# The output layer of the forgetting attention, divided into an upper half over six input tiles, a lower half, and two small end chunks

**Profiler page.** How to read it: one execution, slowest core, us unless ns; L and a number is a source line. 1 busy time by engine, 2 the same in 40 slices (tenths; PEclk the granted TensorE clock), 3 DMA queues, 4 the chain that set the end, 5 groups by cost and what they waited for, 6 DMA issues and landing times.

```text
span 1826.1 us, 25514 instructions
## 1 busy us (share of the span) xinstructions
PE 1689.8 (93%) x9800; PEld 1338.4 (73%) x9800; DVE 1075.1 (59%) x1667; ACT 713.0 (39%) x1075; POOL 91.2 (5%) x130
## 2 busy tenths in 40 slices
PE   4969987999999989999879999999989999888997
PEld 2758766888888767777557888888777777665786
DVE  7799576666466665655546454355664563646343
ACT  4422323332233334444434332333436664545331
POOL 0062110000000000000000000000000000000000
PEclk9979998999999989999989999999989999999998
DMA  8331563334533343433121222322311211211131
GB/s 336 100 90 48 172 216 119 138 132 156 186 134 134 119 160 139 144 124 108 61 71 68 100 89 86 115 92 69 116 70 69 70 70 49 73 52 49 57 125 46
DMA packets 48533, 198.79 MB, mean 109 GB/s; under 512 B 8080, under 2 KB 13040, under 8 KB 34880
## 3 DMA queue, kind: packets, MB, share of 16 engines
q1 hardware_dynamic: 35776, 154.52, 24.5%
q0 software_dynamic: 12672, 43.10, 7.1%
HBM read 192.71 MB, written 4.23 MB: 108 GB/s over the span
## 4 chain that ended last, share of the span: by engine, by line
PE 74%; DVE 9%; issue 6%; ACT 5%; DMA 4%; SPq 1%; POOL 0%; DVEq 0%; ACTq 0%; POOLq 0%
PE ps L489 22%; PE ps L490 21%; PE ps L491 21%; ACT w_hi L927 3%; DMA adaw<-in_ada_w 3%; DVE w_lo L1380 2%; PE ps L580 2%; PE ps L593 2%; PE ps L605 2%; DMA raw<-in_weights 1%; PE ps L750 1%; ACT pw L1030 1%; DVE adaw L1399 1%; PE ps L727 1%; ACT sq L1021 0%
## 5 line engine op out<-in xcount | busy, mean ns | idle before, releaser
L489 PE MATMUL ps<-xn_hi,w_lo 128*128 128x512 f32 x1264 | 511.0, 404 | 24.6 <-DVE xn_lo L1511 11.8
L490 PE MATMUL ps<-xn_lo,w_hi 128*128 128x512 f32 x1264 | 497.8, 394 | 0.0
L491 PE MATMUL ps<-xn_hi,w_hi 128*128 128x512 f32 x1264 | 497.7, 394 | 0.0
L1380 DVE TENSOR_TENSOR w_lo<-raw,w_hi 128x2048 fp32r<-128x2048 f32 (+1 forms) x145 | 311.8, 2151 | 236.7 <-ACT w_hi L927 236.5
L927 ACT ACTIVATE w_hi<-raw 128x2048 fp32r<-128x2048 f32 (+1 forms) x145 | 260.1, 1793 | 139.1 <-PE ps L491 136.6
L489 PEld LDWEIGHTS ps<-xn_hi,w_lo 128*128 128x128 f32 x1264 | 240.9, 191 | 84.6 <-issue 24.2
L491 PEld LDWEIGHTS ps<-xn_hi,w_hi 128*128 128x128 f32 x1264 | 240.5, 190 | 52.0
L490 PEld LDWEIGHTS ps<-xn_lo,w_hi 128*128 128x128 f32 x1264 | 241.2, 191 | 46.4
L489 PE MATMUL ps<-act_hi,w_lo 128*128 128x512 f32 x352 | 139.7, 397 | 3.0 <-DVE w_lo L1380 3.0
L490 PE MATMUL ps<-act_lo,w_hi 128*128 128x512 f32 x352 | 139.2, 396 | 0.0
L491 PE MATMUL ps<-act_hi,w_hi 128*128 128x512 f32 x352 | 139.2, 395 | 0.0
(11 more groups left out here) (375 smaller groups left out, 2407.4 us busy)
## 6 DMA issues: line engine op xcount, KB each, us to landing
raw<-in_weights SPq DMA_DIRECT2D x97, 1024.0 KB, 4.9
adaw<-in_ada_w POOLq DMA_DIRECT2D x80, 512.0 KB, 4.7
raw<-in_weights SPq DMA_DIRECT2D x16, 768.0 KB, 4.2
raw<-in_weights SPq DMA_DIRECT2D x16, 640.0 KB, 3.9
ada<-in_ada_k SPq DMA_DIRECT2D x8, 1024.0 KB, 17.8
fbias<-f_dram SPq DMA_DIRECT2D x16, 256.0 KB, 4.1
raw<-in_weights SPq DMA_DIRECT2D x8, 512.0 KB, 3.5
h<-in_xT SPq DMA_DIRECT2D x1, 2048.0 KB, 10.5
```

Source lines behind the costliest of these rows:

```text
L489: pe.matmul(bank, lo_w, hi_x, start=start, stop=False)
L490: pe.matmul(bank, hi_w, lo_x, start=False, stop=False)
L491: return pe.matmul(bank, hi_w, hi_x, start=False, stop=stop)
L1380: V.tensor_tensor(w_lo[:, b, 0:words], raw[:, b, 0:words], f32(w_hi[:, b, 0:words]), ALU.subtract).then_inc(split_lo, 1)
```

**Starting point.**

| what | value |
|---|---|
| median of the timed runs | 1826.75 us |
| profiled execution, its own time | 1827.79 us |
| its span | 1826.1 us |
| TensorE busy | 1689.8 us (93%) |
| VectorE busy | 1075.1 us (59%) |
| ScalarE busy | 713.0 us (39%) |
| split on VectorE, L1380, mean | 2151 ns |
| split on ScalarE, L927, mean | 1793 ns |
| residual addition, L1463, mean | 749 ns |
| square of a tile of h, L959, mean | 629 ns |
| load of 1024 KB of weights, issue to landing, median | 4.9 us |
| output layer's matmuls, first to last start | 870.9 to 951.2 us |

**Task.**

```python
def fox_mixer(h, w_in, b_f, w_out):
    proj = h @ w_in                       # q, k, v, forget logits; 16 heads of 64
    ...
    def attend_block(args):               # 4 blocks of 128 queries
        s = jnp.einsum('bhqd,bshd->bhqs', q_blk, k) + Fq[..., None] - F[:, :, None, :]
        p = jax.nn.softmax(jnp.where(causal, s, -jnp.inf), axis=-1)
        return jnp.einsum('bhqs,bshd->bqhd', p, v)
    ...
    return o @ w_out                      # (512, 1024) @ (1024, 1024)

h = h + gate * m                          # m: the mixer's result
hn = modulate(h, norm_g[i, 1], shift, scale)   # RMS norm over the 1024 channels
f = conv_ffn(hn, ...)
```

**Change tried.** The layer `fox_out` becomes three. `fox_oa` is the upper half of the output columns (tiles 4 to 7) over input tiles 0 to 5, `fox_ob` the lower half (tiles 0 to 3) over all eight, `fox_oc` the upper half over input tiles 6 and 7. `fox_oa` and `fox_ob` up to tile 6 run between the beats of the last group, with three beats for five steps; the result of `fox_oa` is added to `h` in periods 27 and 29, with no squares. Behind the attention come tile 7 of `fox_ob` and the two chunks of `fox_oc`, of 512 words each.

```diff
-        LAYERS += [("fox_out", 8, 256, 4)]
+        LAYERS += [("fox_oa", 6, 256, 2), ("fox_ob", 8, 256, 2), ("fox_oc", 2, 256, 2)]
...
 TensorE
-                between = spread(beats, (0,), 1)
-                first = FIRST["fox_out"]
+                between = spread(beats, (0, 1, 3), 5)
+                layer("fox_oa", fo_hi, fo_lo, (o_done, 0), between=between)
+                first = FIRST["fox_ob"]
                 for n in (first, first + 1):
-                    product("fox_out", n // 2, n % 2, fo_hi, fo_lo, (o_done, 0), between, (0, 6))
-                for n in (first, first + 1):
-                    product("fox_out", n // 2, n % 2, fo_hi, fo_lo, (o_done, 0), between, (6, 7))
+                    product("fox_ob", n // 2, n % 2, fo_hi, fo_lo, (o_done, 0), between, (0, 7))
                 for _ in beats:
                     pass
                 for n in (first, first + 1):
-                    product("fox_out", n // 2, n % 2, fo_hi, fo_lo, (o_done, 0), None, (7, 8))
-                for n in (first + 2, first + 3):
-                    product("fox_out", n // 2, n % 2, fo_hi, fo_lo)
+                    product("fox_ob", n // 2, n % 2, fo_hi, fo_lo, (o_done, 0), None, (7, 8))
+                layer("fox_oc", lambda k: fo_hi[:, 6 + k], lambda k: fo_lo[:, 6 + k])
...
 ScalarE
                         if p == 0 and g == 3:
-                            split_next(FIRST["fox_out"])
+                            split_next(FIRST["fox_oa"])
+                        if p in (3, 5) and g == 3:
+                            split_next(FIRST["fox_oa"] + p // 2)
...
                 for i in range(4):
-                    n = FIRST["fox_out"] + i
+                    n = FIRST["fox_ob"] + i
                     split_next(n + 1)
                     residual("ffn1")(n // 2, n % 2, i)
...
 VectorE
                         elif p == 0:
-                            split_next(FIRST["fox_out"])
+                            split_next(FIRST["fox_oa"])
+                        elif p in (3, 5):
+                            n = FIRST["fox_oa"] + p // 2 - 1
+                            residual(2, None)(n // 2, n % 2, 2 + p // 2 - 1)
+                            split_next(n + 1)
                 for n in (32, 33):
                     fox_period(n)
                 for i in range(4):
-                    n = FIRST["fox_out"] + i
+                    n = FIRST["fox_ob"] + i
                     residual(2, "ffn1")(n // 2, n % 2, i)
                     split_next(n + 1)
...
-    w["fox_out"] = a["fox_w_out"][0]
+    fox_o = a["fox_w_out"][0]
+    w["fox_oa"], w["fox_ob"], w["fox_oc"] = fox_o[:6 * P, 512:], fox_o[:, :512], fox_o[6 * P:, 512:]
```

More of the change, by code:

```diff
@@ L428, in _ @@
             upto(after)
-            following = ("fox_q2", "fox_q3", "fox_out")[g]
+            following = ("fox_q2", "fox_q3", "fox_oa")[g]
             upto(following, 1)
             load_bias(2 * g + 2)
-            following, count = (("fox_k2", 1), ("fox_k3", 1), ("fox_out", 2))[g]
+            following, count = (("fox_k2", 1), ("fox_k3", 1), ("fox_oa", 2))[g]
             upto(following, count)
```

**Forecast.** TensorE was taken as the limit, except in a few stretches where VectorE and ScalarE hold it up. The terms -3.5 + 1.5 + 0 gave about -2 us, hence 1824.5 us, range 1819.5 to 1829.5 us.

**After the run.** The edit hardly moved the run time (-0.33%).

| | before | after |
|---|---|---|
| median of 8 runs | 1827.77 us | 1821.59 us |
| range of the runs | 1825.49 to 1832.29 | 1819.99 to 1822.14 |
| ratio | | 0.9967, 95% interval 0.9958 to 0.9977 |
| profiled execution, its span | 1826.1 us | 1820.1 us |

The change made the kernel 6.0 us faster by the ratio (interval 4.2 to 7.7 us). First, the page of the kernel after: TensorE's busy time and the additions to the residual, now 52.

The account below looks back on a forecast made before the run.

Parts of the forecast that it names:

- the sum: Whole kernel: -3.5 us from filled waits, +1.5 us new waits, 0 in the tail, about -2 us.
- The long wait in the last group is partly filled: Last group's attention, 3.9 us wait for a transpose's copy: three or four steps ahead fill 2.2 to 2.9, with clock 3 to 4 us.
- The gain is the idle time that the steps fill: Last group's attention: 24 output steps moved between its beats gain only the idle time they fill; 3.5 us in the sum.
- New waits of 1 to 2 us: Periods 27 and 29: two splits and four residual additions on VectorE, mostly hidden, cost 1 to 2 us of new waits.
- the 7.3 us of VectorE's work: Periods 27 and 29: two splits at 2.15 us and four residual additions at 0.75 us, most of it hidden.
- The strongest way to slower: Periods 27 and 29 each open a gap like the 3.9 us one, slow clock behind: 1831 us; slower by over 0.2%, chance 0.20.
- The tail gains nothing, within 2 us: Behind the attention: 34.9 us before, 17.3 us of it moved, 17.6 us left, so no gain, within 2 us.
- 17.6 us were forecast: Tail: the norm's sums start about 17.6 us after the first lower chunk is done.
- taken as a quarter of one of 2048: Tail: splits of 1.8 and 2.15 us, priced at a quarter of that for 512 words.

**Why the prediction was right, and which of its terms was mis-sized.**

The kernel became 6.0 us faster (1827.77 to 1821.59 us, ratio 0.9967). Predicted were 1824.5 us, about 2 us less than 1826.75 us, with a range of 1819.5 to 1829.5 us. Direction, mechanism and range held; the gain was about three times as large as the sum said.

Some words first. A step is three matmuls of the output layer, about 0.7 us; a beat is a piece of the attention on TensorE, three of which make a period; a split is the cutting of a weight chunk into a high and a low part on ScalarE and VectorE; the tail is what stands between the attention and the sums of the next norm; attention and tail together are the stage, 84.03 us before and 78.55 us after.

The main cause: 24 steps of the output layer, which used to run behind the attention, fill waits of TensorE inside the attention of the last group, and keep its clock up. With those steps put back behind the attention, and the new chunks kept, the kernel took 1828.16 us, ratio 1.0001 to the kernel before. With all in place but four beats for five steps instead of three, so that fewer steps stand in front of each beat that waits, it took 1829.25 us, ratio 1.0011, with 3.75 us more of waits and 3.5 us more of slow matmuls than the changed kernel. What counts is thus how many steps stand in front of the beats that wait. Most of the gain comes by the clock: the stage's waits fell by 1.5 us in all, while the same matmuls took 65.2 us outside them instead of 69.2 us, of which 1.5 us are slow clock gone from the attention and 2.0 us from the tail.

The steps of the prediction, one by one:

- *The long wait in the last group is partly filled, 3 to 4 us gained.* Right. It came from 3.89 to 1.55 us, 2.3 us less, and the slow clock behind it, which cost 1.5 us, is gone: 3.8 us. With the split that causes this wait cut to 512 words in both kernels, the kernel before gained 5.3 us by itself, and the change was then worth 3.3 of its 5.5 us in the traces and 2.2 of 6.0 us in the times, these last with overlapping intervals.
- *The gain is the idle time that the steps fill*, of which the sum held only the longest wait. This was the term that was mis-sized. Steps were also left over for 6 places behind the last beat, where TensorE had stood 1.42 us for input tile 7, and three waits of 0.26 to 0.39 us vanished. Together these were 2.45 us, now nothing. So the filling was worth 6.3 us, not 3.5.
- *New waits of 1 to 2 us, by two splits and four additions to the residual in periods 27 and 29.* Too small: they are 1.56 and 1.07 us, 2.6 us together. With both splits cut to a quarter and the additions left in, the waits vanished, the stage was 3.0 us shorter, and the kernel took 1819.99 us, 2.6 us less than the changed one. That most of the 7.3 us of VectorE's work there would hide was right.
- *The strongest way to slower, gaps like the 3.9 us one in these two periods with a slow clock behind them.* It did not come: the clock stays at 1.00 there. It is near, though: with four beats for five steps the two waits were 2.24 and 2.74 us, and slow matmuls followed both.
- *The tail gains nothing, within 2 us.* Right within its bound: from the first lower chunk's end to the norm's sums it took 16.9 us, where 17.6 us were forecast, and the tail gained 1.3 us: 2.0 us of slow clock behind the wait for the third chunk's split went, and 0.7 us of waits came. A split of 512 words, taken as a quarter of one of 2048, was longer than that: 0.69 us on VectorE instead of 0.54 us and 0.61 to 0.63 us on ScalarE instead of 0.45 us. The tail hangs on the small chunks: with their splits run at full length the kernel took 1824.89 us, 3.8 us more.

In the traces the sum then reads: waits of the attention -6.34 + 4.18 = -2.2 us (in it -2.3 for the long one, -2.5 for the others, +2.6 for the new ones), slow clock in the attention -1.5 us, slightly cheaper steps and beats -0.5 us, tail -1.3 us, together -5.5 us.

Of that some is given back behind the stage. TensorE idles more in front of the norm, its granted clock is 0.50 between 950 and 960 us, and from the norm's sums to the next layer's first product it takes 7.79 us instead of 7.36 us. The next projection takes 133.3 us instead of 132.3 us, since 12 of its first matmuls start 0.43 us apart or more, where 7 did before. So 4.0 us of the gain are left at its end. The Trainium skill, "TensorE: Matmul & The Clock Gate", section "What's actually happening", says that the default state is throttled and that activity releases it. The trace agrees: behind a tail in which TensorE idles more, more matmuls are slow.

The timed runs have 6.0 us (interval 4.2 to 7.7 us), and the two profiled executions lie 6.0 us apart too. Of the difference to 4.0 us the traces place 2.5 us in the part behind that projection (731.5 us before, 729.0 us after), where both kernels have the same instructions and the same waits (32.7 and 32.6 us in all). What differs is the clock, most of it at one place. The same wait of 2.9 us is followed by matmuls at half clock in the kernel before and at full clock in the changed kernel (timelines, before and after):

```profile
1689.09 0.47 PE L593 MATMUL ps<-ident,pw 128*128 128x128 f32 x2 [2.89 <-ACT sq L1021]
1689.36 3.56 PE L580 MATMUL ps<-m_k,m_q 96*128 96x512 f32 x4
...
1684.73 0.41 PE L593 MATMUL ps<-ident,pw 128*128 128x128 f32 x2 [2.88 <-ACT sq L1019]
1684.98 1.88 PE L580 MATMUL ps<-m_k,m_q 96*128 96x512 f32 x4
```

That is 1.7 us. No step of the prediction foresaw it, and whether it belongs to the change stays open: the kernel before with the one split cut has full clock there too and needs 728.4 us for this part, the one with the 24 steps put back has half clock and needs 731.7 us, and each was traced once.

**What to carry to other kernels.**

Where a chain on other engines holds up an interleaved stage, count the independent work of TensorE that stands between two of its dependent pieces, not only the work that is there in all: here a change of that ratio alone, from 5 steps for 3 beats to 5 for 4, lost the whole gain of 6.0 us and 2 us more. When such a fill is priced, sum all waits of the stretch and the slow clock behind them, not the longest one. Work moved out of a tail leaves residuals, sums and splits there uncovered, so the pieces that remain must be small: here full-length splits cost 3.8 us.

**What the runs showed of the hardware that was not expected.**

A wait's length alone did not tell whether the clock fell. In the kernel with four beats for five steps a wait of 2.95 us was followed by steps at full speed, and one of 2.24 us by matmuls 0.43 us apart, the 1.2 GHz level, instead of 0.23 us. Waits of 3.89 and 5.18 us in the kernel before were followed by matmuls 0.43 us apart. The first of these waits has a granted clock of 1.00 in its window of the kernel with four beats for five steps (busy us and count of PE, PEld, DVE, ACT and POOL; clock; DMA share; GB/s):

```profile
880.00:890.00 10.00, 9.32 (x67) 6.78 (x68) 5.34 (x23) 4.57 (x14) 0.00 (x0) 1.00 0.23 93
```

Nor did the same wait always cost the same. The 3.89 us wait was followed by 1.5 us of slow clock in the kernel before (granted clock 0.83 between 880 and 890 us, then 1.00) and by 2.8 us in the kernel with the 24 steps put back, whose attention has the same instructions:

```profile
880.00:890.00 10.00, 6.11 (x31) 4.12 (x31) 6.17 (x15) 3.98 (x9) 0.00 (x0) 0.74 0.24 80
890.00:900.00 10.00, 10.00 (x66) 6.55 (x62) 3.32 (x17) 3.44 (x12) 0.00 (x0) 0.91 0.00 0
```

So a microsecond or two of difference between two single traces can be the clock alone.

Also, a step with attention matmuls on both sides took 0.87 us in the kernel before (median of 28) and 0.80 us in the changed one (10); with a step on one side it took 0.79 us (37), with steps on both sides 0.70 us (5).
